# The first mixer of a two-block transformer in three stages: projections by channel in split precision, one scan for both directions, an output projection fed by channel

## What was changed

`mamba_groups` goes, and with it GpSimd's arithmetic in the scan and the masks. h is split once into two float32r parts (`split_rows`: a copy on ScalarE and a subtraction on VectorE for each of 8 slices). `mamba_steps` also loads the convolution's taps, turns the cumulated log decays and the logarithm of dt into rows and stores them. `mamba_inputs` (phase mp) projects 48 channel tiles (32 of x, B, C and 16 of z), each as three float32r products, with convolution or gate behind, and stores the results by channel. `mamba_scan` (phase ms) walks 80 steps, both directions in one: seg comes from a product of 18 rows and a mask, the diagonal blocks of both directions are added before one product, C is scaled by its decay (CE) ahead of the product with the state, and the state carries of the next group run between the steps. `out_project_c` reads x, y and z by channel in quarters of a tile and needs no transposes. Three more constant blocks and a mask are appended to an input. Cut to its core, blank lines left out:

```diff
--- before.py
+++ after.py
@@ mamba_steps, the lines that come in @@
+                with nc.allow_non_contiguous_dma(reason="taps by channel"):
+                    for m in range(NX):
+                        sp.dma_start(cw[:, m, 0:CONV], A["m_conv_w"][0][:, m * P:(m + 1) * P].rearrange("t p -> p t")).then_inc(taps_in, 16)
+                    sp.dma_start(cw[:, :, CONV], A["m_conv_b"][0].rearrange("(m p) -> p m", p=P)).then_inc(taps_in, 16)
...
                 mm.then_inc(cum_done, 1)
+                pe.wait_ge(packed, 2)
+                rp = raw[:, :, :, :].rearrange("p b j h -> p b (j h)")
+                for i, (a, b) in enumerate(turns):
+                    if i == 2:
+                        pe.wait_ge(r2_done, 1)
+                    for j in range(a, b):
+                        mm = pe.transpose(rp[:, i % 2, (j - a) * P:(j - a + 1) * P], pack[:, j].rearrange("p a h -> p (a h)"), C["ident"])
+                    mm.then_inc(p_mm, 1)
@@ mamba_inputs (new) @@
+def mamba_inputs(nc, C, A, S, h1, h2, cw):
...
+            @block.tensor
+            def _(pe):
+                for i in range(n * n3):
+                    c, s = i // n3, i % n3
+                    a, b, _ = spans[s]
+                    if s == 0:
+                        pe.wait_ge(w_split, c + 1)
+                    if i >= BANKS:
+                        pe.wait_ge(*released(i - BANKS))
+                    for t, (w, h) in enumerate(((w1, h1), (w1, h2), (w2, h1))):
+                        for k in range(KD):
+                            mm = pe.matmul(pp[:, i % BANKS, 0:b - a], w[:, c % 2, k], h[:, k, a:b], start=(t == 0 and k == 0), stop=(t == 2 and k == KD - 1))
+                    mm.then_inc(p_mm, 1)
...
+                def taps(q):
+                    w = cw[:, order[xs[q]][1]]
+                    v.wait_ge(u_out, n3 * (q + 1))
+                    ch.done(v.tensor_scalar(acc_[:, :], u[:, q % 2, 0:NW], w[:, 0:1], w[:, CONV:CONV + 1], ALU.mult, ALU.add))
+                    for t in range(1, CONV):
+                        e = v.scalar_tensor_tensor(out=acc_[:, :], in0=u[:, q % 2, t:t + NW], scalar=w[:, t:t + 1], in1=acc_[:, :], op0=ALU.mult, op1=ALU.add)
+                        if t < CONV - 1:
+                            ch.done(e)
+                    e.then_inc(ca_done, 1)
+                    v.wait_ge(ca_done, q + 1)
...
+                for c in range(n + 1):
+                    if c + 1 < n:
+                        split_w(c + 1)
+                    if c >= 1 and order[c - 1][0] == "x":
+                        taps(xs.index(c - 1))
+                    if c < n and order[c][0] == "z":
+                        gate(c, 0)
+                    if c >= 1 and order[c - 1][0] == "x":
+                        silu(xs.index(c - 1))
+                    if c < n and order[c][0] == "z":
+                        gate(c, 1)
+                        gate(c, 2)
@@ mamba_scan (new) @@
+def mamba_scan(nc, C, A, S, tend, edec):
...
+                def load_r(i):
+                    g, j = i // TT, i % TT
+                    if i >= SLOTS:
+                        sp.wait_ge(seg_mm, i - SLOTS + 1)
+                        sp.wait_ge(bcast_mm, i - SLOTS + 1)
+                    for part, p0 in ((0, 0), (1, 5)):
+                        src = S["rows"][part, 0:2 * NH].rearrange("(d g h) t -> g d h t", d=2, g=NG)[g][:, :, j * P:(j + 1) * P]
+                        dst = R[p0:p0 + 1, i % SLOTS].bitcast(F32).rearrange("a d (h t) -> a d h t", h=NHG)
+                        sp.dma_start(dst, src.rearrange("(a d) h t -> a d h t", a=1)).then_inc(r_in[i % SLOTS], 16)
...
+                def states(g, k):
+                    q = STEPS * g + k
+                    pe.wait_ge(xe_done, max(nth_turn(g, k), nth_turn(g, behind(k))))
+                    if q >= 1:
+                        pe.wait_ge(st_done, q)
+                    for d, j in ((0, k), (1, behind(k))):
+                        mm = pe.matmul(SP[:, d], bt[:, j], xe[:, j, d], start=True, stop=True)
+                    mm.then_inc(s_mm, 1)
+                def exponents(i):
+                    g, j = i // TT, i % TT
+                    pe.wait_ge(r_in[i % SLOTS], 32 * (i // SLOTS + 1))
+                    if j == 0:
+                        pe.wait_ge(v_in[g % 2], 64 * (g // 2 + 1))
+                    if i >= 1:
+                        pe.wait_ge(E_done, i)
+                    for d in range(2):
+                        pe.matmul(seg[:, d], V[:, g % 2, d, j * P:(j + 1) * P], R[:, i % SLOTS, d], start=True, stop=False)
+                        mm = pe.matmul(seg[:, d], ident[:, :], M[:, d], start=False, stop=True)
+                    mm.then_inc(seg_mm, 1)
+                    if i >= 1:
+                        pe.wait_ge(B_done, i)
+                    for d in range(2):
+                        mm = pe.matmul(bc[:, d], both[:, :], R[:, i % SLOTS, d], start=True, stop=True)
+                    mm.then_inc(bcast_mm, 1)
+                    if i >= 2:
+                        pe.wait_ge(y_out, i - 1)
+                    t = slice(j * P, (j + 1) * P)
+                    pe.matmul(Y[:, i % 2, 2], cbc[:, g % 3, 0, t], cbc[:, g % 3, 1, t], start=True, stop=True).then_inc(cb_mm, 1)
...
+                def outputs(i):
+                    g, j = i // TT, i % TT
+                    pe.wait_ge(W_done, i + 1)
+                    pe.wait_ge(CE_done, i + 1)
+                    if j == 0:
+                        pe.wait_ge(st_done, STEPS * (g + 1))
+                    for u in range(2):
+                        for part in range(3):
+                            d = part - 1
+                            step = j if d <= 0 else behind(j)
+                            if part and step == 0:
+                                continue
+                            last = part == 2 or (part == 1 and behind(j) == 0)
+                            for e in range(2):
+                                h = 2 * u + e
+                                o = Y[e * HD:(e + 1) * HD, i % 2, u]
+                                if part == 0:
+                                    mm = pe.matmul(o, xt[:, g % 2, j, h * HD:(h + 1) * HD], W[:, i % 2, h * P:(h + 1) * P], start=True, stop=False)
+                                else:
+                                    mm = pe.matmul(o, st[:, g % 2, step, d, h * HD:(h + 1) * HD], CE[:, i % 2, d, h * P:(h + 1) * P], start=False, stop=last)
+                    mm.then_inc(y_mm, 1)
+                pe.wait_ge(c_in, 16)
+                pe.wait_ge(setup, 1)
...
+                        act.activation(E[:, i % 2], seg[:, :, :], ACT.Exp).then_inc(E_done, 1)
+                        act.wait_ge(bcast_mm, i + 1)
+                        if i >= 1:
+                            act.wait_ge(CE_done, i)
+                        act.activation(B[:, :, :], bc[:, :, :], ACT.Exp).then_inc(B_done, 1)
...
+                def weights(i):
+                    g, j = i // TT, i % TT
+                    v.wait_ge(E_done, i + 1)
+                    v.tensor_tensor(E[:, i % 2, 0], E[:, i % 2, 0], E[:, i % 2, 1], ALU.add).then_inc(add_done, 1)
+                    v.wait_ge(add_done, i + 1)
+                    v.wait_ge(cb_mm, i + 1)
+                    if i >= 2:
+                        v.wait_ge(y_mm, i - 1)
+                    v.tensor_tensor(W[:, i % 2].rearrange("p (h t) -> p h t", h=NHG), E[:, i % 2, 0].rearrange("p (h t) -> p h t", h=NHG), rows(Y[:, i % 2, 2]), ALU.mult).then_inc(W_done, 1)
+                    v.wait_ge(B_done, i + 1)
+                    cc = cbc[:, g % 3, 1, j * P:(j + 1) * P].rearrange("p (a t) -> p a t", a=1).to_broadcast([P, 2 * NHG, P])
+                    v.tensor_tensor(CE[:, i % 2].rearrange("p d (h t) -> p (d h) t", h=NHG), B[:, :, :].rearrange("p d (h t) -> p (d h) t", h=NHG), cc, ALU.mult).then_inc(CE_done, 1)
+                def ends(g, j, n):
+                    v.wait_ge(t_out, TT * g + n + 1)
+                    if n == 0 and g >= 1:
+                        v.wait_ge(s_mm, STEPS * g)
+                    for d in range(2):
+                        e = v.tensor_tensor(xe[:, j, d].rearrange("p (h c) -> p h c", h=NHG), xt[:, g % 2, j].rearrange("p (h c) -> p h c", h=NHG),
+                                            heads(tend[:, j, d * NH + g * NHG:d * NH + (g + 1) * NHG]), ALU.mult)
+                    e.then_inc(xe_done, 1)
+                def carry(g, k):
+                    q = STEPS * g + k
+                    if k == 0 and g >= 2:
+                        v.wait_ge(y_mm, TT * (g - 1))
+                    new = st[:, g % 2, k + 1]
+                    if k:
+                        for d in range(2):
+                            e = v.tensor_tensor(new[:, d].rearrange("p (h c) -> p h c", h=NHG), st[:, g % 2, k, d].rearrange("p (h c) -> p h c", h=NHG),
+                                                heads(edec[:, k, d, g * NHG:(g + 1) * NHG]), ALU.mult)
+                        e.then_inc(mul_done, 1)
```

(132 more changed lines are left out.)

827 lines of the change are left out of this document (366 added, 461 removed).

## The program it belongs to

```python
def ssd_scan(xs, dt, a, bm, cm, init_state, need_y=True):    # chunks of M_CHUNK = 128
    la_cum = jnp.cumsum(dtc * a, axis=2)
    to_end = jnp.exp(la_cum[:, :, -1:] - la_cum) * dtc
    states = jnp.einsum('bcsgn,bcsgr,bcsgrp->bcgrpn', bc, to_end, xc)
    chunk_decay = jnp.exp(la_cum[:, :, -1])
    # carry * chunk_decay + state, chunk after chunk -> prev, final
    decay = jnp.exp(jnp.where(causal, seg, -jnp.inf))         # seg = la_cum[l] - la_cum[s]
    cb = jnp.einsum('bclgn,bcsgn->bclsg', cc, bc)
    w = cb[..., None] * decay * dtc[:, :, None]
    y_diag = jnp.einsum('bclsgr,bcsgrp->bclgrp', w, xc)
    y_off = jnp.einsum('bclgn,bcgrpn,bclgr->bclgrp', cc, prev, jnp.exp(la_cum))
    return (y_diag + y_off).reshape(xs.shape), final

def mamba_mixer(...):
    def project(h):
        z, xbc, dt = jnp.split(h @ in_w, [M_DI, M_DI + M_CONV_CH], axis=-1)   # 1024 -> 2048, 4096, 64
        xbc = jax.nn.silu(dwconv_centred(xbc, conv_w, conv_b))                # 5 taps
        ...                                                                    # xs, bm, cm by group; dt = softplus
    ...                                                                        # ctx then latent, forward and reversed
    def finish(y, xs, z):
        y = (y + dsk * xs.astype(F32)).reshape(b_, L, M_DI).astype(z.dtype)
        return rmsnorm(y * jax.nn.silu(z), norm_w) @ out_w                     # 2048 -> 1024
```

## Where the time went without the edit

| what | us |
|---|---|
| median of 3 runs (lowest, highest) | 6,145.45 (6,138.78, 6,154.26) |
| the profiled execution, and its span | 6,148.23, 6,146.2 |
| TensorE, VectorE, ScalarE, GpSimd busy over the span | 4,862.3, 3,032.9, 1,464.6, 1,206.8 |
| mean granted TensorE clock over the span | 0.884 |
| first instruction of phase mg | 226.23 |
| TensorE busy from 1,700 to 1,750, 1,750 to 1,800, 1,800 to 1,850 | 35.35, 29.17, 17.79 |
| TensorE busy from 2,050 to 2,100, 2,100 to 2,150 | 50.00, 20.16 |

### Its profile

How to read it: one execution, slowest core, us unless ns; L and a number is a source line. 1 busy time by engine, 2 the same in 40 slices (tenths; PEclk the granted TensorE clock), 3 DMA queues, 4 the chain that set the end, 5 groups by cost and what they waited for, 6 DMA issues and landing times. The chain is left out here.

```text
span 6146.2 us, 67206 instructions
## 1 busy us (share of the span) xinstructions
PE 4862.3 (79%) x25334; PEld 3629.3 (59%) x25334; DVE 3032.9 (49%) x5498; ACT 1464.6 (24%) x2955; POOL 1206.8 (20%) x1382
## 2 busy tenths in 40 slices
PE   6489988988958788999985966771798788559995
PEld 1356656666647647888864756770476436436663
DVE  1157787777773305777754117764765224132222
ACT  1011111111113303444432113322433212101111
POOL 0013333333330002100001004422300110123331
PEclk8599999999979899999997987885899899679997
DMA  6101000111013211000033220001002313448886
GB/s 204 24 21 30 23 23 14 30 30 30 9 50 106 86 62 35 3 8 8 9 108 108 84 94 18 18 14 50 6 8 79 99 56 106 170 175 348 344 344 241
DMA packets 287624, 503.12 MB, mean 82 GB/s; under 512 B 96436, under 2 KB 188596, under 8 KB 260292
## 3 DMA queue, kind: packets, MB, share of 16 engines
q1 hardware_dynamic: 231944, 414.32, 19.5%
q0 software_dynamic: 48448, 84.46, 4.0%
q10 hardware_dynamic: 6912, 0.05, 0.1%
HBM read 535.92 MB, written 96.98 MB: 103 GB/s over the span
## 5 line engine op out<-in xcount | busy, mean ns | idle before, releaser
L1470 PE MATMUL mg_acc<-h0T,mg_wx 128*128 128x512 f32 (+1 forms) x1536 | 590.7, 541 | 62.2 <-DMA mg_wx<-in_m_in_w_dram 62.2
L1613 POOL TENSOR_TENSOR mg_L<-constants,m_la 128x512 fp32r<-128x512 f32 x320 | 385.4, 1228 | 585.8 <-PE mg_seg L1506 514.2
L1470 PEld LDWEIGHTS mg_acc<-h0T,mg_wx 128*128 128x128 f32 x1536 | 306.2, 199 | 314.9 <-issue 232.4
L1478 PE MATMUL mg_acc<-mg_wz,h0T 128*128 128x256 f32 x1280 | 295.1, 394 | 31.7 <-DVE mg_zt L1679 31.7
L970 PE MATMUL a_at_O<-a_at_pT,a_v 128*64 128x128 f32 x2560 | 307.4, 275 | 0.0
L1478 PEld LDWEIGHTS mg_acc<-mg_wz,h0T 128*128 128x128 f32 x1280 | 253.3, 199 | 72.6 <-DVE mg_zt L1679 35.7
L970 PEld LDWEIGHTS a_at_O<-a_at_pT,a_v 128*64 128x64 f32 x2560 | 276.7, 137 | 21.6 <-issue 21.6
L1515 PE MATMUL mg_Y<-mg_xd,mg_W 128*128 128x64 f32 x1280 | 183.0, 291 | 112.7 <-DVE mg_W L1714 112.5
L1515 PEld LDWEIGHTS mg_Y<-mg_xd,mg_W 128*128 128x128 f32 x1280 | 180.4, 209 | 145.7 <-DVE mg_W L1714 135.7
L522 PE MATMUL m_out_acc<-m_out_w,m_out_aT 128*128 128x512 f32 x960 | 238.4, 406 | 17.2 <-DVE m_out_w L582 17.2
L1546 ACT COPY mg_u<-mg_acc 128x512 f32<-128x512 f32 (+1 forms) x96 | 49.5, 516 | 836.6 <-PE mg_acc L1470 836.6
(11 more groups left out here) (530 smaller groups left out, 10245.3 us busy)
## 6 DMA issues: line engine op xcount, KB each, us to landing
mw_gate<-in_moe_w_gate_dram SPq DMA_DIRECT2D x32, 2048.0 KB, 15.5
mw_up<-in_moe_w_up_dram SPq DMA_DIRECT2D x32, 2048.0 KB, 20.7
mw_down<-in_moe_w_down_dram SPq DMA_DIRECT2D x32, 2048.0 KB, 12.6
mod_w<-in_mod_w_dram SPq DMA_DIRECT2D x12, 2048.0 KB, 8.0
mg_wx<-in_m_in_w_dram SPq DMA_DIRECT2D x32, 512.0 KB, 6.6
scratch_my<-mg_yy POOLq DMA_DIRECT2D x80, 128.0 KB, 2.3
m_out_a<-scratch_my SPq DMA_DIRECT2D x10, 1024.0 KB, 4.8
n_x<-scratch_h SPq DMA_DIRECT2D x18, 512.0 KB, 3.2
```

The source lines that it names most:

```text
L1470: mm = pe.matmul(acc[:, q, 0:b - a], wx[:, k, c], hT[:, k, a:b], start=(k == 0), stop=(k == KD - 1))
L1478: mm = pe.matmul(acc[:, q, 0:GW], hT[:, k, j * P:(j + 1) * P], wz[:, k], start=(k == 0), stop=(k == KD - 1))
L1613: e = p.tensor_tensor(L[:, i % 2, r], m, part[:, j, hs].bitcast(F32).rearrange("p (h a) -> p h a", a=1).to_broadcast([P, NHG, P]), ALU.mult)
```

## Forecast, written ahead of the run

TensorE, mostly float32 projection, was taken to bound the old phase. After: 275 + 645 + 15 + 515 + 285 = 1,735 us against about 2,105, 370 less, plus 15 for hand-overs: 5,790 us, range 5,710 to 5,920.

## Timing with the edit

New time over old: 0.9452, so faster.

The median is 5,809.84 us (5,799.42 to 5,815.81, 4 runs) against 6,145.12 us before (4 runs): a ratio of 0.9452, 95% interval 0.9433 to 0.947, so 335 us less. The profiled execution's span is 5,797.6 us.

The account below looks back on a forecast made before the run.

Parts of the forecast that it names:

- The old phase is bound by TensorE, mostly by projection: First mixer's main phase before: TensorE about nine tenths busy, VectorE not far behind; float32 projection matmuls 886 us together.
- Projections: 645 us at 217 ns for a product of 512 columns: New projections: 48 channel tiles at 13.4 us, three float32r products per slice, 645 us; VectorE, about 10 us a tile, hides.
- The forecast's 209 ns: Lower end of 209 to 217 ns per 512-column product, from the old output projection at clock 1.00, TensorE never idle.
- Scan: 5.9 us a step, 515 us with its start and end: New scan: 80 steps, TensorE 5.6 us each, 5.9 with waits, 470 us in all, plus 45 for start and end.
- Before the projections: start near 275 us: Phases ahead grow some 40 us, but tap loads move under that work; first projection starts near 275 instead of 281 us.
- Output projection: 280 us instead of about 305: Output projection loses its transposes and starts on its first quarter: 280 us instead of about 305; the sum uses 285.
- The way to be slower, a scan that runs serially at 11 us a step: Scan's semaphore chain, exponent to weights to product, runs serially: 11 us or more a step, about 6,190 us; slower 0.04.
- a sum of 1,750: Forecast up to the output projection's end: terms summing to 1,735 us, plus 15 for hand-overs between phases.

## Review

### Why the prediction was right, and which step missed

The main cause of the 335 us is that the projections use three float32r products instead of one float32 product. With that form alone put back, the changed kernel took 6,000.3 us, 190 us more than 5,809.8, and its projections 828 us instead of 664, at the same clock of 1.00. The second cause is the scan's release from GpSimd: the old kernel, with GpSimd's masked decays cut to one column of 128, took 5,999.6 us, 141 us less than its own 6,140.4. In the profile 84 us of that are TensorE's idle time; the rest went with a clock of 0.98 instead of 0.94, and since that kernel computes with other values, its cause is open. The third is where the convolution's taps are loaded: put back at the head of the projections, they cost 44 us. The sum, 375 us, is 40 more than was gained. The effects were measured on two kernels and need not add, and against them stand phases ahead that are 15 us longer, a new gap of 37 us between projections and scan, and an output projection that is 22 us longer. The profiles say the same in another way: between the first projection product and the scan's end TensorE's projections were busy 222 us less (886 to 664), its idle time fell by 132 us (184 to 52), and its other work rose by 21; together 333 us, where the stretch got 332 us shorter. Of the 222 us, 164 are the product's form; the other 58 are the difference between float32 projections mixed with the scan at a clock of 0.94 and the same in a stream of their own at 1.00, and no run divides them further.

- **The old phase is bound by TensorE, mostly by projection.** Right in its main part: its projections were busy 886 us of 1,519. VectorE, called not far behind, was busy 1,104 us, 73%. TensorE was idle for 184 us, and 112 of them were waits for W, the product of exponent and C.B, from VectorE. The prediction gave GpSimd's absence only as a price for VectorE and did not say that this was where the old scan lost time.
- **Projections: 645 us at 217 ns for a product of 512 columns.** Measured 664. The price was low: from one eviction (ScalarE's copy out of PSUM, at 906.70 us) to the next (912.14), 24 products of 512 columns took 5.44 us, 227 ns each. The forecast's 209 ns had been worked out from 239 instructions in 50 us, 36 of them the output projection's short transposes, and 217 was too little of a correction. The stream ran without waits at a clock of 1.00, and VectorE hid behind it as forecast, with 354 of 664 us. That is 7.4 us for a channel tile and not 10; a tap took 1.56 us and not 1.8.
- **Scan: 5.9 us a step, 515 us with its start and end.** Measured 523 us from the last projection product to the last output product, 37 of it the gap, in which the last convolution, its store and the masks' loading follow one another. 80 steps and group 0's serial chain took 486 us, close to the forecast, but the terms of its step were off in both directions, and their agreement is luck. In a step at a clock of 1.00 the six float32r products took 2.4 us and not 1.3: the four that form the summed log decays (seg) start 0.43 us apart (1,017.00, 1,017.43, 1,017.86 and 1,018.29 us), where the projections' stand 0.23. The 24 short float32 records took 1.5 us and not 2.8, 61 ns each and not 123. The states took 1.1 us and not 0.8. TensorE binds: with each direction's diagonal multiplied separately it was busy 45 us more in the profile and the kernel took 38 us more, though VectorE had less. With GpSimd multiplying beside VectorE the kernel took 53 us more. In that profile the scan was 54 us longer, 19 of them more idle time of TensorE; the other 35 went with a clock of 0.86 instead of 0.92, whose cause is open.
- **Before the projections: start near 275 us.** Measured 248.2. The phases ahead became 15 us longer (the next one's first instruction at 241.6, not 226.2 us) and not 40, and the taps were hidden under them: the first product came 6.6 us after that instruction, where it had come 54.8 us after it.
- **Output projection: 280 us instead of about 305.** This step failed: the forecast had it faster, and it took 330 us instead of 308, to the next layer's first load. Its first product comes 46 us after the scan's last (31 us before, from the last store's issue); both helping engines wait for all constants, the gates last. In the steady part a tile of 104 instructions takes 24.4 us (213 in 50 us); before, one of 112 took 23.4 (239 in 50 us). The terms are read from the rows below the list. From start to start a product costs 227 ns, and four of the old transposes cost 0.36 us, so that a tile's 16 had cost only 1.4 us. Now eight matmuls for the sums of squares take 0.8 us a tile, and TensorE idles 3 us in 50, about 1.5 a tile, waiting for the second part of an activation quarter. Moving the single-element loads to another queue changed nothing (5,807.5 us); what holds this start is open, as the gates were not moved.
- **The way to be slower, a scan that runs serially at 11 us a step**, did not come: TensorE was idle for 15 us in 486.

Rows of the output projection in its steady part (start, duration, instruction), first of the new one, then of the old one:
```profile
1599.83 14.67 PE L536 MATMUL m_out_acc<-m_out_w,m_out_a 128*128 128x512 f32 x64
1614.34 0.95 PE L518 MATMUL m_out_ss<-constants,m_out_total 128*128 128x1 f32 x8
1615.15 5.75 PE L536 MATMUL m_out_acc<-m_out_w,m_out_a 128*128 128x512 f32 x24
```

```profile
1930.42 0.60 PE L505 MATMUL m_out_pt<-constants,m_out_a 128*128 128x128 f32 x4
1930.78 3.46 PE L522 MATMUL m_out_acc<-m_out_w,m_out_aT 128*128 128x512 f32 x14
```

The misses were 27 us early at the start, 12 us over in projections and scan, and 30 over in the output projection. Together they are 15 us over a sum of 1,750, as the first cancels much of the rest, so it is in part luck that the forecast of 5,790 lay only 20 us under 5,810; the main mechanism, cheaper projections in an unbroken stream and a scan bound by TensorE, held.

### What to carry to other kernels

Price a new stream from the distance between two evictions of that form of product, not from a mean over mixed instructions, nor from a group's busy time where groups alternate. Check the terms of a sum one by one even if the sum comes out. Where GpSimd computes beside VectorE, compare one VectorE instruction with and without it: taking the arithmetic away from GpSimd can save time though no engine waits for GpSimd. That an operand moved to PSUM would help too is suggested by the rows, and no run here tried it. Small strided loads belong under earlier work, not ahead of weights on the same queue.

### What the runs showed of the hardware

- A float32 product of 512 columns took 0.86 us at a granted clock of 1.00 (two records, 0.43 us apart), and three float32r ones of the same size 0.68 us. Not every float32r product of 512 columns was that cheap: in the scan the four that form seg (18-row and 128-row weights in turn) started 0.43 us apart at the same clock. Why is open.
- VectorE's instructions with two SBUF inputs were 26 to 59% longer beside GpSimd's arithmetic (1,219 to 1,537 ns and 420 to 667 ns); those with one input in PSUM kept their 687 ns.
- TensorE's clock fell in the scan in a stretch where its matmul row was busy throughout. Windows of 8 us of after:
```profile
core 0: us, PE busy (x) PEld busy (x) DVE busy (x) ACT busy (x) POOL busy (x), PEclk, DMA share, GB/s
...
1072.00:1080.00 8.00, 8.00 (x45) 4.38 (x43) 5.81 (x10) 2.79 (x4) 1.43 (x2) 1.00 0.47 188
1080.00:1088.00 8.00, 8.00 (x63) 5.77 (x62) 5.88 (x9) 3.77 (x5) 0.71 (x1) 0.88 0.07 20
1088.00:1096.00 8.00, 8.00 (x42) 5.30 (x39) 4.95 (x9) 2.68 (x4) 0.72 (x1) 0.71 0.10 29
```

The engine was busy 8.00 of 8 us before and during the fall to 0.71. Over the whole scan the granted clock was 0.92 in this execution, 0.88 in the one with the taps loaded late and 0.83 in the one with float32 products, with 486, 502 and 531 us; time multiplied by clock is 447, 442 and 441. The Trainium skill, page "TensorE: Matmul & The Clock Gate", section "What's actually happening", has half rate as the default, which activity releases. The start of the scan fits (0.70 from 950 to 1,000 us, behind the gap); the fall at 1,080 us comes without an idle stretch in the rows, and no run here tells what caused it.
